# Scaling both attention maps of a step on ScalarE, and none on GpSimd, in a two-stack transformer kernel

## What was changed

Every `normalise` task goes to ScalarE, with an estimated cost of 750 ns in the scheduler instead of 1000 ns; GpSimd's version, its semaphore and TensorE's wait on it are gone, and GpSimd's list holds `low_part` alone.

```diff
@@ -545,9 +545,7 @@
                 elif s.flipped:
-                    on_pool = s.flavour != "dilated" and j == 0
-                    s.normal[j] = self.task("POOL" if on_pool else "ACT", "normalise", (s, j),
-                                            1000, "pool_normal" if on_pool else "act_normal", [s.combine], prio=0)
+                    s.normal[j] = self.task("ACT", "normalise", (s, j), 750, "act_normal", [s.combine], prio=0)
                     done = s.normal[j]
@@ -1236,21 +1234,8 @@
-            def normalise(s, j):
-
-                lg = step_logits(s)
-                pool.wait_ge(S["combined"], s.combine.n)
-                for t in range(T):
-                    part = lg[:, j, tile_cols(s, t)]
-                    by = recips[:, s.slot, 2 * j + t:2 * j + t + 1].to_broadcast(list(part.shape))
-                    ins = nc.gpsimd.tensor_tensor(part, part, by, ALU.mult)
-                ins.then_inc(S["pool_normal"], 1)
-
             for k in order["POOL"]:
-                if k.kind == "low":
-                    low_part(k.it)
-                elif k.kind == "normalise":
-                    normalise(*k.it)
+                low_part(k.it)
@@ -1528,8 +1513,6 @@
                 if s.flavour == "differential":
                     pe.wait_ge(S["maps_mixed"], s.mixed.n)
-                elif s.normal[j].eng == "POOL":
-                    pe.wait_ge(S["pool_normal"], s.normal[j].n)
                 else:
                     pe.wait_ge(S["act_normal"], s.normal[j].n)
```

More of the change, by code:

```diff
@@ L1067, in build @@
             "scores_ready", "logits_ready", "max_ready", "probs_ready", "combined", "pv_ready",
-            "out_hi", "sub_normed", "act_normal", "pool_normal",
+            "out_hi", "sub_normed", "act_normal",
             "out_taken", "out_gated", "maps_mixed", "dve_chain", "index_ready", "index_relu", "index_added", "x_kept")}
```

## The program it belongs to

```python
# first stack, layer i (kinds 0, 1, 2, 0): x @ w_in, rope, attention of 12 heads
# (selected keys / dilated / block-sparse), and 4 heads over a memory of 256 rows
p = softmax(q @ k.T * scale + mask); mix = p @ v
mo = softmax(qm @ mk.T * HEAD_DIM ** -0.5) @ mv
x = layer_norm(ALPHA * x + concat(mix, mo) @ w_out[i], ln1_g[i], ln1_b[i])
x = layer_norm(ALPHA * x + swiglu(x, w_gate_up[i], w_down[i]), ln2_g[i], ln2_b[i])
# second stack, layer l: three branches (differential, latent, sliding window with sinks)
oa = rms_norm((softmax(s0) - lam * softmax(s1)) @ v, da_subln[l])
ob = softmax(s_mla) @ v_m
oc = softmax(concat(s_window, sink))[..., :-1] @ v_c
x = x + rms_norm((sum over branches of gate * ((o * silu(z)) @ w_br)) @ w_out[l], norm_post[l])
x = x + sigmoid(x @ w_ple_gate[l]) * (p[l] @ w_ple_proj[l])
```

## Where the time went without the edit

| | |
|---|---|
| median of the runs | 1874.78 us |
| the profiled execution's own time | 1875.14 us |
| its span in the trace | 1873.3 us |
| granted TensorE clock, mean | 1.00 of full speed |
| TensorE matmul busy | 1844.6 us (98%) |
| GpSimd busy | 1518.5 us (81%) |
| VectorE busy | 937.6 us (50%) |
| ScalarE busy | 913.0 us (49%) |

### Profiler output for the unedited kernel

The page is one execution under the profiler, slowest core; times in us unless marked ns, Lnnn a source line. Parts: engine busy times, 40 slices in busy tenths (PEclk is TensorE's granted clock), DMA queues, the critical chain, the costliest instruction groups (busy, mean ns, idle before and its releaser), DMA issues.

```text
span 1873.3 us, 28399 instructions
## 1 busy us (share of the span) xinstructions
PE 1844.6 (98%) x9850; PEld 1529.8 (82%) x9850; DVE 937.6 (50%) x2297; ACT 913.0 (49%) x1519; POOL 1518.5 (81%) x1298
## 2 busy tenths in 40 slices
PE   8999999999999999999999999999999999999999
PEld 7778888877888887788888678888888888788887
DVE  6774441456343245444157744406766435465635
ACT  5564444454444445454435644434545545444643
POOL 7768999885899877798977769998787888778785
PEclk9999999999999999999999999999999999999999
DMA  8445665554766654466555456656654555555453
GB/s 297 133 155 170 191 212 193 180 182 133 201 190 213 202 169 147 140 189 212 193 156 153 151 172 186 211 194 189 181 168 142 158 186 191 161 172 172 127 178 112
DMA packets 217076, 330.62 MB, mean 176 GB/s; under 512 B 11964, under 2 KB 109800, under 8 KB 216936
## 3 DMA queue, kind: packets, MB, share of 16 engines
q1 hardware_dynamic: 209024, 323.21, 55.2%
q10 hardware_dynamic: 7912, 5.59, 1.0%
HBM read 325.35 MB, written 3.41 MB: 175 GB/s over the span
## 4 chain that ended last, share of the span: by engine, by line
PE 93%; DVE 5%; issue 1%; POOL 1%; ACT 0%; DMA 0%; DVEq 0%; ACTq 0%
PE acc L1498 20%; PE acc L1499 19%; PE acc L1505 17%; PE acc L1467 14%; PE acc L1468 7%; PE tps L1433 3%; PE acc L1520 3%; PE acc L1501 2%; PE ops L1562 2%; PE tps L1538 2%; PE acc L1457 1%; PE acc L1459 1%; PE acc L1458 1%; POOL w_lo L1235 1%; PE ops L1445 1%
## 5 line engine op out<-in xcount | busy, mean ns | idle before, releaser
L1235 POOL TENSOR_TENSOR w_lo<-raw,w_hi 128x512 fp32r<-128x512 f32 (+2 forms) x1210 | 1477.3, 1254 | 308.0 <-ACT w_hi L1263 306.3
L1263 ACT CAST w_hi<-raw 128x1024 fp32r<-128x1024 f32 (+3 forms) x608 | 613.9, 1012 | 737.8 <-PE acc L1505 418.5
L1498 PE MATMUL acc<-w_hi,xT 128*128 128x512 f32 (+3 forms) x1168 | 449.2, 388 | 3.5 <-issue 2.8
L1499 PE MATMUL acc<-w_lo,xT 128*128 128x512 f32 (+3 forms) x1168 | 432.8, 374 | 0.0
L1467 PE MATMUL acc<-xT,w_hi 128*128 128x512 f32 x1152 | 402.1, 394 | 0.0
L1505 PE MATMUL acc<-w_hi,xT 128*128 128x512 f32 (+3 forms) x1104 | 321.0, 372 | 0.3 <-DVE xT L1775 0.3
L1468 PE MATMUL acc<-xT,w_lo 128*128 128x256 f32 x1152 | 320.3, 278 | 0.0
L1498 PEld LDWEIGHTS acc<-w_hi,xT 128*128 128x128 f32 x1168 | 220.3, 189 | 50.9 <-issue 16.0
L1467 PEld LDWEIGHTS acc<-xT,w_hi 128*128 128x128 f32 x1152 | 215.9, 187 | 49.4
L1499 PEld LDWEIGHTS acc<-w_lo,xT 128*128 128x128 f32 x1168 | 220.9, 189 | 32.2
L1505 PEld LDWEIGHTS acc<-w_hi,xT 128*128 128x128 f32 x1104 | 201.6, 188 | 37.6 <-DVE xT L1775 1.0
(11 more groups left out here) (230 smaller groups left out, 2245.4 us busy)
## 6 DMA issues: line engine op xcount, KB each, us to landing
raw<-in_w_gate_up SPq DMA_DIRECT2D x176, 512.0 KB, 4.5
raw<-in_w_in SPq DMA_DIRECT2D x104, 512.0 KB, 4.0
raw<-in_w_down SPq DMA_DIRECT2D x88, 512.0 KB, 4.4
raw<-in_w_out SPq DMA_DIRECT2D x48, 512.0 KB, 3.5
raw<-in_w_in_a SPq DMA_DIRECT2D x32, 512.0 KB, 4.1
raw<-in_w_in_b SPq DMA_DIRECT2D x20, 512.0 KB, 4.5
raw<-in_w_mem_kv SPq DMA_DIRECT2D x16, 512.0 KB, 4.0
raw<-in_w_in_c SPq DMA_DIRECT2D x16, 512.0 KB, 4.6
```

What stands on the lines that cost most here:

```text
L1235: ins = nc.gpsimd.tensor_tensor(lo[:, i:i + n], both[:, i:i + n], hi[:, i:i + n].bitcast(F32), ALU.subtract)
L1263: nc.scalar.copy(ring(w_hi, u.u % SPLIT, u), ring(raw, u.u % RAW, u)).then_inc(S["hi_ready"], 1)
L1498: nc.tensor.matmul(o, hi[:, tok], wh, start=first_k, stop=False)
L1499: ins = nc.tensor.matmul(o, hi[:, tok], wl, start=False, stop=False)
```

## Forecast, written ahead of the run

TensorE was taken to bound the kernel; 3.8 us lost to later second maps against 3.2 us gained at transposes gave no measurable change, 1875.5 us, between 1870.0 and 1881.5 us.

## Measured

Change in run time: +0.37%.

The changed kernel takes 1883.52 us (median of five runs, 1880.28 to 1884.87). The kernel before, run beside it, takes 1875.05 us. The ratio is 1.0037, 95% interval 1.0027 to 1.0048: slower by 0.37%, about 7 us. The profiled execution is the quickest of the five, 1880.28 us with a span of 1878.5 us, 5.2 us over the 1873.3 us of before.

A forecast was written before the change was run, and what follows sets the result against it.

The forecast's parts named there:

- At most 28.7 us is open: TensorE's idle time in the 1873.3 us span, its matmul stream being busy 1844.6 us; little of it put down to maps.
- Both engines have slack: GpSimd to fall from 1518.5 to about 1474 us, ScalarE to rise from 913.0 to about 951 us, half the span.
- those sums: Scaling work moved: 44.2 us off GpSimd, 38.3 us onto ScalarE; claimed worth nothing by themselves, neither engine setting the end.
- a tenth of that 38 us comes through: Second maps' transposes: scaling one after the other adds 38 us of latency over 42 steps; 3.8 us lost if a tenth shows.
- 3.2 us gained: Transposes on TensorE: their idle time waiting for GpSimd's scaling, 3.2 us in all, which the change can remove.
- path to a slower end: Later second maps meet stretches with few weight products to fill: about 1881 us; slower by over 0.2% given chance 0.29.
- The scheduler will reorder: Order of tasks around the scalings: waits may move by a few microseconds either way.

## Review

### Why the prediction was wrong

**The main cause.** The changed kernel is slower because the scheduler, told that both scalings of a step are done by ScalarE at an estimated 750 ns each, laid an order of all tasks that costs about 5 us by itself: with that order kept and the first map's scaling left out altogether, so that the moved work was done by no engine, the kernel still took 1881.07 us (ratio 1.0029, 1.0018 to 1.0041), against 1883.52 us (1.0037) with it. In that run the transposes of the maps waited for no scaling. Of the 5.6 us by which its products came late, 0.9 us belong to a wait in layer 1 that the changed kernel, with the same order, doesn't have (last paragraph of this section). In the trace of the changed kernel the loss is 1.7 us where layer 0 closes its output projection (the first residual addition runs at 149.07 us instead of 145.28 us, and the transposes behind the layer norm lose the weight products that had covered the norm), 2.6 us in layer 3, 0.6 us in layer 2. The loss in layer 0 comes with the new order alone: 1.7 to 2.0 us with the first map scaled by ScalarE, by GpSimd or not at all, and at most 0.4 us in the three kernels that keep the order of before.

**The moved work has a price of its own, which does not add to it.** With the order of before kept instruction for instruction on TensorE and the first map scaled by ScalarE, the kernel took 1881.6 us (ratio 1.0026). So undoing only one half of the change, the order or the work, doesn't bring the time back. The new order isn't a blunder: it takes the waits for scalings away from the transposes (16.4 us in the old order, 6.4 us in the changed kernel) and pays about as much elsewhere. Either half of the change alone costs about 5 us; both together cost 7 us by the ratio, not 10. In the new order the work itself is worth 0.08% by the medians (1.0037 against 1.0029), and the two intervals overlap; the two profiled executions show nothing of it (1880.28 us with the work, 1880.72 us without).

**"At most 28.7 us is open, and little of it belongs to the maps."** The first half bounds a gain, and none came. The second read the waits of the kernel before as if they were fixed, and they belong to its order and its engines: the transposes waited 5.8 us for scalings before, 16.4 us with the first map moved in the same order, and 6.4 us in the changed kernel, which loses elsewhere.

**"Both engines have slack, so those sums are worth nothing by themselves."** This step failed, by use of an average. ScalarE is 49% busy over the span, but 82% in the last attention steps of layer 3 (9.86 of 12 us), and 98% in the changed kernel (11.81 of 12 us). Spare multiplications of the same sizes on ScalarE, with GpSimd still scaling the first maps, cost 0.23% (1879.71 us with them behind the second scaling, 1879.88 us ahead of it). Work worth nothing would have cost nothing.

**"The second map is ready 0.9 us later in 42 steps, a tenth of that 38 us comes through, against 3.2 us gained."** The mechanism was seen, its size and the gain were off. The two halves of a causal map's scaling (34 of the 42 maps) took 0.79 us together, not 0.9 us, as they overlap by 497 + 397 - 790 = 104 ns. The Trainium skill, ScalarE: Activation LUTs, section "What ACT_TABLE_LOAD costs", puts the overlap of back-to-back ACTIVATEs at about 93 ns; the 104 ns of the trace come near it. With the first map on ScalarE in the order of before, the waits at the transposes grew by 10.6 us and the span by 6.0 us, a sixth of 38 us. The gain of 3.2 us never came: without GpSimd the transposes waited 6.4 us for ScalarE instead of 5.8 us for both. The prediction's path to a slower end, a quarter of the 38 us exposed and 1881 us in all, came near the 1881.6 us of that run. For the changed kernel the nearness is luck: its transposes waited 0.6 us longer, and it lost its time elsewhere.

**"The scheduler will reorder, which may move the waits by a few microseconds either way."** This is the step that failed first and decided the sign: the new order was put at zero on average, without a reason, and measured about 5 us. All three other kernels with an order laid for ScalarE alone were slower than the forecast of 1875.5 us: 1881.07 us without the first scaling, 1884.23 us with an estimate of 850 ns instead of 750 ns, 1891.08 us with the first map back on GpSimd (that one with a wait for GpSimd of its own making). Why the scheduler's order is the slower one was not shown: no run varied its rule, and none gave it ScalarE with the old estimate of 1000 ns.

**What the forecast left out.** The other four runs of the changed kernel took 1882.55 to 1884.87 us, with mean granted clocks of 0.998 to 0.999, while the profiled one at 1.000 took 1880.28 us. A thousandth of the clock over the span is 1.9 us, so these 2.3 to 4.6 us are of the size that TensorE's clock takes. This is inferred and not shown. No trace of these four runs exists, and a mean of 0.999 alone is no proof: the trace with the first scaling left out also reads 0.999, with half clock only in its last 2.5 us, behind TensorE's last matmul. Other kernels' traces do show half clock in layer 3, below.

**What stays open.** About 0.9 us in layer 1 (a wait for the copy of the memory's keys and values at 439 us: 0.8 us in the kernel before and in the changed one, 1.7 us in the traces of the six other kernels that were run) follows neither the order nor ScalarE's load. Each kernel has one trace, so differences under about 1 us at one place aren't settled.

### What to carry to other kernels

Where a list scheduler fixes the order, moving a task to another engine is two changes, its place and the order of everything else; keep the order and move the task, then keep the new order and take the task out, before you say which of them costs; here either alone cost about 5 us and both together 7 us. Read an engine's slack in the stretch where the task stands: 49% over the span was 82% in the steps that count. And if a wait vanishes from where it was expected, as it did at the transposes here, compare the start times of a stream that both kernels share, such as the weight products: the loss shows where that shift grows.

### What the runs showed that was not expected

TensorE, 98% busy over the span, lost half of its clock for some microseconds amid the kernel in three of the eight traces. In the run with an estimate of 850 ns the granted clock fell from 2.4 to 1.2 GHz for 3.4 us in layer 3 (windows of that run; columns as in the windows above: length, then busy us of PE, PEld, DVE, ACT, POOL, granted clock, DMA share, GB/s):

```profile
1066.00:1072.00 6.00, 5.19 (x33) 3.78 (x35) 4.43 (x9) 5.62 (x21) 1.87 (x2) 1.00 0.21 50
1072.00:1075.00 3.00, 2.08 (x13) 1.57 (x10) 0.60 (x2) 2.98 (x11) 0.63 (x1) 0.88 0.20 77
1075.00:1078.00 3.00, 3.00 (x12) 2.46 (x12) 1.11 (x2) 2.61 (x5) 1.26 (x2) 0.55 0.00 0
```

The value 0.55 is a mean over 3 us of two levels: from 1074.3 to 1077.6 us the row reads 0.50, and 1.00 on both sides. In the 8.3 us ahead of the fall TensorE was busy for 6.57 us. The trace with spare work behind the second scaling has half clock from 1072.7 to 1079.5 us, and the one with the first map on GpSimd in the new order has two stretches of 3.4 us, near 1029 and 1087 us. The Trainium skill, TensorE: Matmul & The Clock Gate, section "What's actually happening", gives two levels, 1.2 and 2.4 GHz; the traces agree, half and full and nothing between.

The changed kernel's own trace has a very similar stretch, 6.55 of the same 8.3 us busy, and no fall. That a fall in some runs and not in others spreads them over 1880.28 to 1884.87 us is likely, but not shown. Of 34 later runs of the kernel before, 30 show a mean granted clock of 1.000.
